# Loading the first activations and weight panels of a decoder layer from two DMA queues instead of one

## The chip, the cores and the metric

The kernel runs on the 8 cores of one Trainium2 chip, each with its own instruction streams for TensorE (PE in the profile), VectorE (DVE), ScalarE (ACT), GpSimd (POOL) and SyncE (SP). The metric is the device time of the slowest core in microseconds; lower is better. The cores do not exchange data in this kernel.

## The reference

One decoder layer on 512 tokens of width 1024, in fp32. Cut to what matters:

```python
hn = _rmsnorm(h, g_pre_mix[l])
proj = hn @ w_in[l]
(nq, nkc, nvc, nks, nvs, nkw, nvw, ngate, dq, dk, dv, hq, hf, hi, hg) = jnp.split(proj, split_pts, axis=-1)
o_nsa = _nsa(...)      # three-branch sparse attention, with compressed keys and values from nkc, nvc
o_dil = _dilated(...)  # dilated sliding windows
o_hg = _hgrn2(hq, hf, hi, hg, lower_bounds[l])   # gated linear recurrence
mix = jnp.concatenate([o_nsa, o_dil, o_hg], axis=-1) @ w_out[l]
h = h + _rmsnorm(mix, g_post_mix[l])
u = jnp.square(jax.nn.relu(_rmsnorm(h, g_pre_mlp[l]) @ w_up[l]))
h = h + _rmsnorm(u @ w_down[l], g_post_mlp[l])
gate = jax.nn.sigmoid(_rmsnorm(h, g_ple[l]) @ w_ple_gate[l])
h = h + (p[l] @ w_ple_proj[l]) * gate
```

## The kernel before

Each core owns 64 tokens. It computes keys, values and recurrence inputs for all tokens up to its own (padded to 512 columns) and the rest for its own tokens alone. All weights come as 59 panels of 128 x 2048 fp32, 1 MB each, used in one fixed order. SyncE streams them into a ring of buffers: `load(n)` waits until the buffer's last user is through and issues one transfer.

The first stage, which the change touches, is the projection of x with two panels at once, P_HF (forget logits of the recurrence) and P_KCV (compressed keys and values). The contraction over 1024 is done in 8 tiles of 128 rows, numbered 0 to 7. The host has put x (transposed) and the two panels side by side, so that for each tile 512 columns of x (part 0) and 512 columns of weights (part 1) lie together. The buffer is `front`, [128, 8 tiles, 2 parts, 512], fp32, and it is loaded in six pieces (`PIECES`): tile 0 as `first[0]` (x) and `first[1]` (weights), 256 KB each with 2 KB to a partition; tiles 1, 2 and 3 as `ones_in[0..2]`, 512 KB each with 4 KB to a partition; tiles 4, 5 and 6, 7 as `twos_in[0..1]`, 1 MB each with 8 KB to a partition. Each piece has a semaphore `front_in[i]`.

PE multiplies in a rounded format, so each fp32 operand is split in two parts, high and low, and each product is three matmuls (`three`, lines 903 to 905). For each tile:

- ScalarE rounds x, scaled by the norm's gain (`x_round`, line 414: Xhi), and the weights (`both_hi`, line 409: W0), and squares x for the norm (`square`, line 404).
- VectorE subtracts for the low parts (`x_rest`, line 639: Xlo; `both_lo`, line 634: W1) and adds the squares up (`add_square`, line 646).
- PE does 12 matmuls for both panels (tiles 0 to 3), then P_HF's 6 for tiles 4 to 7, with P_KCV's between and behind them.

The order on ScalarE and VectorE is written out by hand, and both engines work through it strictly in order: x_round(0), both_hi(0), x_round(1), both_hi(1), square(0), x_round(2), both_hi(2), square(1), x_round(3), both_hi(3), square(2), square(3), x_round(4), x_round(5), both_hi(4), and so on. PE waits for `x_lo` and `lo_first` ahead of each tile; before tile 4 for `lo_first` of 5. While it waits for tile 0 it multiplies ones 18 times (line 954), 36 instructions, as a warm-up.

The gain vector `gpre` (4 KB, 32 bytes to each of 128 partitions) is the only transfer that ScalarE issues; it is needed by ScalarE and VectorE before tile 0. Behind it ScalarE waits for a constant, does a small Sqrt (line 398, with its table load), and waits for gpre:

```python
act.dma_start(gpre_s, gpre).then_inc(S["gain_in"], 16)
act.wait_ge(S["ones_set"], 1)
nc.scalar.activation(st[:, 59:60], eps[:, 0:1], ACT.Sqrt)
act.wait_ge(S["gain_in"], 16)
```

All other transfers are SyncE's: the pieces of the front (lines 328, 330, 333), then `load(P_HI)` and the constants `cst` (160 KB), then P_HQ and the other panels in order, with small tables between them. After the front stage PE projects its own tokens with P_HQ, P_HG and P_GT (line 935), and so through the layer; the last panels are those of the gate (line 1378).

Of the kernel before, what the change touches and what calls it, by code (L numbers as in the profile page):

```python
# [19 lines left out]
SEQ, DM, DFF, PLE = 512, 1024, 4096, 256  # L20
# [100 lines left out]
def build(nc, first, ones_in, twos_in, xo, pt, wst, gpre, gvec, gpost, pos, w2, ctab, lmask, cst, out):  # L121
# [3 lines left out]
    with ctx:  # L125
# [3 lines left out]
        def sem(name):  # L129
            return ctx.enter_context(nc.semaphore(name))  # L130
# [20 lines left out]
        def view(a, n):  # L151
            return arena[:, a:a + n]

        ring = [view(take(PAN), PAN) for _ in range(SLOTS)]
        front = view((SLOTS - 1) * PAN, KT * 2 * SEQ).rearrange("p (k a t) -> p k a t", a=2, t=SEQ)
# [89 lines left out]
        front_in = [sem(f"front_in{n}") for n in range(7)]  # L245
# [28 lines left out]
        def w_hi(n, a, b):  # L274
            return W0[:, SPLIT.index(n) % NBUF, a:b]
# [16 lines left out]
        def width(n):  # L292
            return KT * GW if n == P_GT else PAN
# [5 lines left out]
        PIECES = ((0, 1), (1, 2), (2, 3), (3, 4), (4, 6), (6, 8))  # L299
# [3 lines left out]

        block = ctx.enter_context(nc.Block())

        @block.sync
        def _(sp):
            def load(n):
                s = slot_of[n]
                if before[n] is not None:  # L310

                    if before[n] in SPLIT:
                        sp.wait_ge(S["lo_done"], SPLIT.index(before[n]) + 1)
                    else:
                        sp.wait_ge(S["w_used"], before[n] + 1)
                elif s == SLOTS - 1:
                    sp.wait_ge(S["x_own"], 1)
                elif s >= SLOTS:

                    n0, value = FREED[s - SLOTS]  # L320
                    sp.wait_ge(S[n0], value)
                if len(ring[s].shape) == 2:
                    sp.dma_start(ring[s][:, 0:width(n)], wst[n - P_HQ, :, 0:width(n)]).then_inc(raw_in[s], 16)
                else:
                    sp.dma_start(ring[s], wst[n - P_HQ].rearrange("p (h c) -> p h c", h=2)).then_inc(raw_in[s], 16)

            for h in range(2):
                sp.dma_start(front[:, 0, h, :], first[h]).then_inc(front_in[(0, 6)[h]], 16)
            for i in range(1, 4):
                sp.dma_start(front[:, i, :, :], ones_in[i - 1].rearrange("p (a t) -> p a t", a=2)).then_inc(front_in[i], 16)  # L330
            for i in range(4, 6):
                a, b = PIECES[i]
                sp.dma_start(front[:, a:b, :, :], twos_in[i - 4].rearrange("p (k a t) -> p k a t", a=2, t=SEQ)).then_inc(front_in[i], 16)
            load(P_HI)
            sp.dma_start(consts, cst).then_inc(S["const_in"], 16)
            for n in (P_HQ, P_HG, P_GT, P_K, P_Q, P_Q + 1, P_Q + 2, *range(P_C0, N_PANELS)):
                if n == FIRST_IN[3]:

                    sp.wait_ge(S["row_ev"], 8)
                    sp.dma_start(XO, xo).then_inc(S["late_in"], 16)  # L340
                load(n)
                if n == P_GT:

                    sp.dma_start(masks, lmask).then_inc(S["mask_in"], 16)
                    sp.dma_start(pos_s, pos).then_inc(S["small_in"], 16)
                    sp.dma_start(w2s, w2).then_inc(S["small_in"], 16)
                    sp.dma_start(gvec_s, gvec).then_inc(S["small_in"], 16)
                    sp.dma_start(ptr, pt).then_inc(S["ptr_in"], 16)
                if n == FIRST_IN[0] - 1:

                    sp.wait_ge(S["tr_mm"], 2)
                    sp.wait_ge(S["ad_done"], 1)
                    sp.dma_start(tab, ctab).then_inc(S["tab_in"], 16)
                if n == FIRST_IN[0]:

                    for a in range(2):
                        sp.dma_start(gpost_s[a], gpost[:, a, :]).then_inc(S["late_in"], 16)

            for q in range(4):
                c = slice(q * P, (q + 1) * P)  # L360
                sp.wait_ge(S["o_done"], q + 1)
                sp.dma_start(out[:, c], G[:, c]).then_inc(S["out_sent"], 16)
            sp.wait_ge(S["out_sent"], 64)
# [13 lines left out]
        def _(act):  # L377
# [7 lines left out]
            def hi(n):  # L385
# [7 lines left out]
                    act.wait_ge(S["w_used"], SPLIT[k - NBUF] + 1)  # L393
                nc.scalar.activation(w_hi(n, 0, PAN), ring[s], ACT.Copy).then_inc(S["hi_done"], 1)  # L394

            act.dma_start(gpre_s, gpre).then_inc(S["gain_in"], 16)
            act.wait_ge(S["ones_set"], 1)
            nc.scalar.activation(st[:, 59:60], eps[:, 0:1], ACT.Sqrt)
            act.wait_ge(S["gain_in"], 16)
# [1086 lines left out]
```

## Time and profile before

| | us |
|---|---|
| median of 3 runs | 223.27 (222.41 to 223.43) |
| the profiled execution, its own time | 221.23 |
| span of its slowest core, 2 (first to last instruction) | 219.4 |
| spans of all 8 cores | 217.7 to 219.4 |
| PE busy in that span | 212.8 (97%) |
| VectorE, ScalarE busy | 87.4, 81.0 |
| data moved by the core, mean rate | 66.35 MB, 302 GB/s |

The times in rows of the trace are from the start of the span on core 2. The profiled execution's own time is 1.8 us longer than the span. A matmul's time in the rows is longer than the step from one to the next, as they overlap in the array.

### The profile page before, as it was taken

Reading aid. Unit: us, or ns where it says so; the run is one execution under the profiler, and the core shown is the slowest. Engines: PE = TensorE matmul, PEld = TensorE weight load, DVE = VectorE, ACT = ScalarE, POOL = GpSimd, SP = SyncE. Lnnn points to the kernel's source line nnn. Section 1 sums busy time; section 2 is a strip of 40 time slices with the busy share of each in tenths; the row PEclk is TensorE's granted clock in tenths of the full one; section 3 lists DMA queues with packets and bytes.
Section 4 is the critical chain, followed back from the end, with each engine's and each line's share of the span. In section 5 each row is a group of like instructions: output and inputs, shape, how many; then the busy total and the mean of one; then the engine's idle time right before and its main releaser. Section 6 shows DMA issues by size and latency. Waiting matters only on the chain.

```text
span 219.4 us, 3697 instructions; the slowest of 8 cores (217.7 to 219.4 us)
## 1 busy us (share of the span) xinstructions
PE 212.8 (97%) x1581; PEld 140.9 (64%) x1581; DVE 87.4 (40%) x183; ACT 81.0 (37%) x132; POOL 1.1 (1%) x10
## 2 busy tenths in 40 slices
PE   8899999999999999999999989999999999999994
PEld 8687779986977677796776868353333333333783
DVE  1389479996797241481953130040010010000422
ACT  4399589764320573334424340311011020000151
POOL 2000000000000000000000000000000000000000
PEclk9999999999999999999999999999999999999998
DMA  6999999999998599999099999999999999999971
GB/s 130 286 342 322 300 307 334 345 340 339 348 336 296 163 254 317 345 348 369 39 258 304 302 349 330 358 329 335 348 354 345 342 339 307 314 293 369 340 268 48
DMA packets 13184, 66.35 MB, mean 302 GB/s; under 512 B 1648, under 2 KB 2800, under 8 KB 7408
## 3 DMA queue, kind: packets, MB, share of 16 engines
q1 hardware_dynamic: 13024, 66.11, 91.1%
q8 instruction: 12, 0.20, 0.5%
q14 instruction: 4, 0.03, 0.1%
q10 hardware_dynamic: 144, 0.00, 0.0%
HBM read 65.85 MB, written 0.26 MB: 301 GB/s over the span
## 4 chain that ended last, share of the span: by engine, by line
PE 81%; DMA 16%; DVE 1%; ACT 1%; issue 1%; SPq 0%
PE bank L903 13%; PE bank L1329 13%; DMA arena<-wst 12%; PE bank L905 12%; PE bank L904 12%; PE bank L1226 9%; PE bank L935 4%; PE bank L1039 3%; DMA arena<-ones_in 3%; PE bank L1087 1%; PE bank L1113 1%; PE bank L1103 1%; PE bank L1378 1%; PE bank L948 1%; PE bank L1275 1%; PE bank L1018 1%
## 5 line engine op out<-in xcount | busy, mean ns | idle before, releaser
L903 PE MATMUL bank<-Xhi,W 128*128 128x512 f32 (+1 forms) x80 | 30.6, 383 | 1.0 <-DVE W L634 1.0
L1226 PE MATMUL bank<-arena 128*64 128x512 f32 x136 | 30.6, 595 | 0.8 <-issue 0.8
L905 PE MATMUL bank<-Xhi,W 128*128 128x512 f32 (+1 forms) x80 | 29.4, 367 | 0.0
L904 PE MATMUL bank<-Xlo,W 128*128 128x512 f32 (+1 forms) x80 | 29.3, 367 | 0.0
L903 PE MATMUL bank<-W,Xhi 128*128 128x256 f32 (+1 forms) x64 | 23.0, 359 | 0.0
L905 PE MATMUL bank<-W,Xlo 128*128 128x256 f32 (+1 forms) x64 | 21.6, 338 | 0.0
L904 PE MATMUL bank<-W,Xhi 128*128 128x256 f32 (+1 forms) x64 | 21.5, 336 | 0.0
L1226 PEld LDWEIGHTS bank<-arena 128*64 128x64 f32 x136 | 9.4, 137 | 17.9 <-issue 17.4
L903 PEld LDWEIGHTS bank<-Xhi,W 128*128 128x128 f32 x80 | 15.1, 188 | 5.5 <-issue 1.4
L859 DVE TENSOR_TENSOR arena<-bank,arena 128x256 f32<-128x256 f32 x2 | 0.8, 425 | 41.3 <-ACT arena L573 41.3
L905 PEld LDWEIGHTS bank<-Xhi,W 128*128 128x128 f32 x80 | 15.1, 189 | 2.6
L904 PEld LDWEIGHTS bank<-Xlo,W 128*128 128x128 f32 x80 | 15.1, 189 | 2.5 <-issue 0.2
L1329 PE MATMUL bank<-arena 128*64 128x512 f32 x64 | 14.7, 598 | 0.0
L1329 PE MATMUL bank<-late,arena 128*64 128x512 f32 x64 | 14.2, 592 | 0.0
L622 DVE TENSOR_TENSOR W<-arena,W 128x2048 fp32r<-128x2048 f32 x6 | 13.7, 2283 | 0.1
L903 PEld LDWEIGHTS bank<-W,Xhi 128*128 128x128 f32 x64 | 12.2, 190 | 1.9 <-issue 1.1
L905 PEld LDWEIGHTS bank<-W,Xlo 128*128 128x128 f32 x64 | 12.1, 190 | 1.4
L394 ACT ACTIVATE W<-arena 128x2048 fp32r<-128x2048 f32 x6 | 11.5, 1909 | 3.9 <-PE bank L905 3.4
L904 PEld LDWEIGHTS bank<-W,Xhi 128*128 128x128 f32 x64 | 12.2, 191 | 0.8
L573 ACT ACTIVATE arena<-bank 128x512 f32<-128x512 f32 x2 | 1.2, 597 | 26.4 <-PE bank L1226 26.4
L1329 PEld LDWEIGHTS bank<-late,arena 128*64 128x64 f32 x64 | 4.6, 137 | 9.1 <-issue 9.1
L880 DVE TENSOR_SCALAR arena<-bank,arena 128x512 f32<-128x512 f32 x2 | 1.5, 751 | 20.5 <-PE bank L1329 20.5
(223 smaller groups left out, 291.4 us busy)
## 6 DMA issues: line engine op xcount, KB each, us to landing
arena<-wst SPq DMA_DIRECT2D x42, 1024.0 KB, 19.4
late<-wst SPq DMA_DIRECT2D x14, 1024.0 KB, 20.4
arena<-twos_in SPq DMA_DIRECT2D x2, 1024.0 KB, 13.2
arena<-ones_in SPq DMA_DIRECT2D x3, 512.0 KB, 8.8
arena<-ctab SPq DMA_DIRECT2D x1, 1424.0 KB, 9.8
arena<-first SPq DMA_DIRECT2D x2, 256.0 KB, 3.1
arena<-gpost SPq DMA_DIRECT2D x2, 256.0 KB, 8.4
arena<-xo SPq DMA_DIRECT2D x1, 256.0 KB, 12.5
```

What stands on the lines that cost most here:

```text
L394: nc.scalar.activation(w_hi(n, 0, PAN), ring[s], ACT.Copy).then_inc(S["hi_done"], 1)
L622: V2.tensor_tensor(w_lo(n, 0, PAN), ring[slot_of[n]], w_hi(n, 0, PAN).bitcast(fp32), ALU.subtract).then_inc(S["lo_done"], 1)
L903: mm(dst, a[0], b[0], start=start, stop=False)
L904: mm(dst, a[0], b[1], start=False, stop=False)
L905: return mm(dst, a[1], b[0], start=False, stop=stop)
L935: ins = mm(dst[r, 0:w], X2[:, k, :], ring[slot_of[n]][:, k * w:(k + 1) * w], start=(k < 2), stop=(k >= KT - 2))
L948: ins = mm(dst[:, n * OWN:(n + 1) * OWN], src[:, n * P:(n + 1) * P], scale, start=True, stop=True)
L1018: ins = mm(bank[4 + lev // 4][r, o:o + HGC], KD7[r, c], QD7[r, c], start=True, stop=True)
L1039: ins = mm(bank[2 + b][o:o + 2 * NC, 0:HID], CT[b][:, m, :, :].rearrange("p k n -> p (k n)"), ring[slot_of[n + m // 8]][:, (m % 8) * HID:( ...
L1087: mm(bank[4][r, :], QT[r, g, :], T[r, 0, :], start=True, stop=True)
L1226: ins = mm(dst[half * OWN:(half + 1) * OWN, :], x, cols_of(n, o, o + 512), start=start, stop=stop)
L1329: ins = mm(bank[up_banks[h][b]][half * OWN:(half + 1) * OWN, :], XL[:, k, :], cols_of(n, c, c + 512), start=(i == 0), stop=(i == KT - 1))
```

## The change

SyncE keeps `first[0]`, `ones_in[0]` and `twos_in[0]`, and goes on with `load(P_HI)`. ScalarE now issues `first[1]` ahead of gpre, and behind gpre `ones_in[1]`, `ones_in[2]` and `twos_in[1]`, all ahead of its wait for the constant and its Sqrt. Destinations, semaphores and all that consumes the data stay as they are.

```diff
+        def single(queue, i):
+            queue.dma_start(front[:, i, :, :], ones_in[i - 1].rearrange("p (a t) -> p a t", a=2)).then_inc(front_in[i], 16)
+
+        def double(queue, i):
+            a, b = PIECES[i]
+            queue.dma_start(front[:, a:b, :, :], twos_in[i - 4].rearrange("p (k a t) -> p k a t", a=2, t=SEQ)).then_inc(front_in[i], 16)
+
         @block.sync
...
-            for h in range(2):
-                sp.dma_start(front[:, 0, h, :], first[h]).then_inc(front_in[(0, 6)[h]], 16)
-            for i in range(1, 4):
-                sp.dma_start(front[:, i, :, :], ones_in[i - 1].rearrange("p (a t) -> p a t", a=2)).then_inc(front_in[i], 16)
-            for i in range(4, 6):
-                a, b = PIECES[i]
-                sp.dma_start(front[:, a:b, :, :], twos_in[i - 4].rearrange("p (k a t) -> p k a t", a=2, t=SEQ)).then_inc(front_in[i], 16)
+            sp.dma_start(front[:, 0, 0, :], first[0]).then_inc(front_in[0], 16)
+            single(sp, 1)
+            double(sp, 4)
             load(P_HI)
             sp.dma_start(consts, cst).then_inc(S["const_in"], 16)
...
+            act.dma_start(front[:, 0, 1, :], first[1]).then_inc(front_in[6], 16)
             act.dma_start(gpre_s, gpre).then_inc(S["gain_in"], 16)
+            single(act, 2)
+            single(act, 3)
+            double(act, 5)
             act.wait_ge(S["ones_set"], 1)
             nc.scalar.activation(st[:, 59:60], eps[:, 0:1], ACT.Sqrt)
             act.wait_ge(S["gain_in"], 16)
```

## Rows read from the trace of the kernel before

**Rows 1.** The page, busy time, share of the span and instructions of the engines

```profile
PE 212.8 (97%) x1581; PEld 140.9 (64%) x1581; DVE 87.4 (40%) x183; ACT 81.0 (37%) x132; POOL 1.1 (1%) x10
```

**Rows 2.** Waits of PE: who for whom, us in total, times, longest

```profile
PE bank L903 <- DVE W L634: 1.0, 1, 1.0
```

**Rows 3.** The chain that ended last, in order: start us, us, what

```profile
1.65 6.66 DMA arena<-ones_in
...
10.59 0.47 PE bank L903
...
186.64 27.41 DMA arena<-wst
```

**Rows 4.** Busy time by windows: us, engines, PE clock, DMA share, GB/s

```profile
104.00:108.00 4.00, 4.00 (x23) 3.34 (x22) 3.86 (x10) 2.00 (x3) 0.00 (x0) 1.00 0.19 80
```

**Rows 5.** Waits of SyncE's queue from 97 to 131 us

```profile
SPq L323 <- DVE W L622: 25.2, 2, 14.9
```

**Rows 6.** Timeline of ScalarE: start us, us, line, operation [idle before <-releaser]

```profile
3.89 0.72 ACT L414 ACTIVATE Xhi<-arena 128x512 fp32r<-128x512 f32 x1 [1.22 <-DMA arena<-gpre]
...
8.34 0.72 ACT L414 ACTIVATE Xhi<-arena 128x512 fp32r<-128x512 f32 x1 [3.21 <-DMA arena<-ones_in]
...
10.98 0.73 ACT L414 ACTIVATE Xhi<-arena 128x512 fp32r<-128x512 f32 x1 [0.88 <-DMA arena<-ones_in]
...
12.65 0.71 ACT L414 ACTIVATE Xhi<-arena 128x512 fp32r<-128x512 f32 x1
...
18.21 1.34 ACT L414 ACTIVATE Xhi<-arena 128x512 fp32r<-128x512 f32 x2
```

**Rows 7.** Timeline of TensorE and VectorE in the front stage

```profile
1.03 5.81 PE L954 MATMUL bank<-arena 128*128 128x128 f32 x36 [1.03 <-POOL arena L368]
...
5.39 0.68 DVE L634 TENSOR_TENSOR W<-arena,W 128x512 fp32r<-128x512 f32 x1
...
6.59 0.48 PE L903 MATMUL bank<-Xhi,W 128*128 128x512 f32 x1
...
18.87 0.19 PEld L903 LDWEIGHTS bank<-Xhi,W 128*128 128x128 f32 x1 [0.26 <-DVE W L634]
```

**Rows 8.** Single DMA issues: engine, KB, us from issue to landing

```profile
arena<-first SPq DMA_DIRECT2D x1, 256.0 KB, 2.9
arena<-gpre ACTq DMA_DIRECT2D x1, 4.0 KB, 3.1
arena<-ones_in SPq DMA_DIRECT2D x1, 512.0 KB, 9.6
arena<-twos_in SPq DMA_DIRECT2D x1, 1024.0 KB, 14.6
arena<-wst SPq DMA_DIRECT2D x1, 1024.0 KB, 16.2
```

**Rows 9.** Timeline of SyncE: when ones_in[2], twos_in[1] and P_HI are issued

```profile
2.59 0.43 SPq L330 DMA_DIRECT2D arena<-ones_in  x1
...
3.60 0.89 SPq L333 DMA_DIRECT2D arena<-twos_in  x1
...
4.53 0.74 SPq L323 DMA_DIRECT2D arena<-wst  x1
```

**Rows 10.** DMA queues: packets, MB, share; whole span for one, 2.5 to 3.0

```profile
q10 hardware_dynamic: 144, 0.00, 0.0%
...
q1 hardware_dynamic: 84, 0.16, 93.3%
q10 hardware_dynamic: 85, 0.00, 9.5%
```

**Rows 11.** Busy time by windows in the front stage, as in rows 4

```profile
0.00:16.60 16.60, 14.57 (x74) 12.71 (x75) 7.46 (x12) 10.11 (x17) 1.15 (x10) 1.00 0.88 250
4.00:5.00 1.00, 1.00 (x10) 1.00 (x9) 0.27 (x1) 1.00 (x2) 0.00 (x0) 1.00 0.26 25
10.60:18.80 8.20, 8.20 (x36) 6.64 (x36) 6.96 (x11) 7.82 (x13) 0.00 (x0) 1.00 0.99 331
```

## The prediction

> **What bounds the kernel now.** I began with the page: TensorE is busy for 97% of the span [rows 1]. Its longest wait on another engine's work is 1.0 us, ahead of a matmul of the front stage [rows 2]. So PE runs almost without a break, and whatever it loses at the start is in the end. The chain of waits says the same from the other side: it leaves the transfer of ones_in[0] (issued at 1.65, 6.66 us long), enters PE at 10.59 and stays on PE's chain until 186.64; its last long piece is a weight panel, issued then and in 27.41 us later [rows 3]. That DMA end is no cushion. The queue almost runs dry at 104 to 108 us (80 GB/s) [rows 4], because SyncE waits for slots until VectorE, itself behind PE, has split a panel (14.9 and 10.3 us, 25.2 in all [rows 5]), and streams from then on. If PE is late, so is the stream. I therefore carry a shift of PE at the front to the end one for one.
>
> The change touches only the front, so next I read that stage. ScalarE starts tile 0 at 3.89, after gpre, and tile 1 at 8.34 and tile 2 at 10.98, both after an ones_in transfer; tile 3 follows at 12.65 without a wait [rows 6]. PE's first matmul comes at 6.59, when the warm-up is through, though VectorE had finished its part at 6.07 (5.39 + 0.68); the first weight load of tile 4 comes at 18.87, after 0.26 us for VectorE [rows 7]. All pieces travel in SyncE's queue in the order of need: ones_in[0] lands at 8.31, ones_in[2] at 12.2 (2.59 + 9.6), twos_in[1] at 18.2 (3.60 + 14.6), then panel P_HI at 20.7 (4.53 + 16.2) [rows 8, 9]. I use this as a clock of bytes: 1.05 MB (first, ones_in[0]) are in at 8.3, 1.57 MB at 10.95 (tile 2's wait), 2.1 MB at 12.2, the 4.19 MB of the whole front at 18.2, 5.24 MB at 20.7. The share of the slowest of the 16 engines is in it.
>
> **How two queues share.** Before the change ScalarE's queue (q10) carries only gpre, beside SyncE's (q1). gpre is 4 KB and lands 3.1 us after its issue; first[0], issued beside it, is 256 KB and lands after 2.9 us [rows 8]. A transfer of 1/64 the bytes took longer. The packets show why: gpre is 144 packets, that is one for each of 128 partitions and 16 more, 9 on each of 16 engines; first[0], with 128 partition rows too, has as many. From 2.5 to 3.0 us q10 had 85 packets (next to no bytes) and q1 84 [rows 10]. So the queues take turns packet by packet, whatever the packets' size. A row, and so a packet, is 2 KB in first, 4 KB in ones_in, 8 KB in twos_in and in a panel.
>
> **The change, part by part.**
>
> Order in the queues. Each transfer has 9 packets on an engine, so the turns pair the n-th transfer of SyncE with the n-th of ScalarE: first[0] with first[1]; ones_in[0] with gpre; twos_in[0] with ones_in[1]; P_HI with ones_in[2]; the constants with twos_in[1].
> - first[0] and first[1] are both in after 0.5 MB, as now: about 4.4 us.
> - gpre, now at the head, goes behind first[1] and takes turns with ones_in[0]: both are in at about 8.3. ScalarE and VectorE wait for gpre before tile 0. So tile 0 starts at 8.35 and not at 3.89, and its first matmul, 2.70 us behind in this trace (6.59 - 3.89, of which 0.4 is the warm-up, so 2.3), at 10.65 and not 6.59: 4.1 us later. The four more issues on ScalarE ahead of its table load (0.43 each, as SyncE's third of ones_in [rows 9]: 1.7 us) are hidden under this wait; with gpre early (in at 4.3, as it is issued 0.43 later) they would start tile 0 at some 4.5.
> - Tile 1 is there at once. One tile is 12 matmuls; the 36 of 10.60 to 18.80 take 8.2 us, 2.73 a tile [rows 11]. PE does tiles 0 to 2 from 10.65 to 18.9; ones_in[1] is in after 2.6 MB, about 13.7, tile 2's operands 2.2 later (as for tile 0) at 15.9; PE needs them at 16.1 and doesn't wait.
> - ones_in[2] is in when first, ones_in, twos_in[0] and P_HI are: 4.19 MB, the same bytes as now the whole front, so 18.2 instead of 12.2. This is the step that decides. It gets every second packet, half as large as P_HI's.
>
> The sum. From tile 3's start on ScalarE to the first matmul of tile 4 there are 6.22 us (18.87 - 12.65) of ScalarE and VectorE work in fixed order [rows 6, 7]. With tile 3 at 18.2, tile 4 starts at 18.2 + 6.22 = 24.4, against 18.87: 5.6 us later. PE would be ready for it at 18.9 + 2.73 = 21.6, or, if tile 3 is ready at 20.4, at 23.1; it waits either way. twos_in[1], after 5.4 MB at some 21.5, is needed when ScalarE reaches tile 6, now 18.21 [rows 6], then 5.6 later at 23.8: hidden. From tile 4 on everything runs as now. The profiled execution took 221.23 us, 1.8 beside its span of 219.4: it becomes 226.8. It lies 2.0 below the median of the runs, so I carry the 5.6 over: 223.27 + 5.6 = 228.9.
>
> Bounds of this term: 4.15 MB had moved by 16.6 (250 GB/s from 0) [rows 11], 1.6 before the slowest engine's share was in; without that lag it is 4.0 us (227.3). Above, I add 0.9 us, half of what the cores' spans differ by (217.7 to 219.4): 229.8. I take 5.6, as the lag was there for every piece.
>
> One thing speaks for a gain at the same place: the transfers stop almost wholly from 4.0 to 5.0 us (25 GB/s) [rows 11], between first and the bulk of ones_in. If a second queue fills it, all front times fall by up to 1 us; nothing in the rows says that it would.
>
> The other weighing is of issue time. ones_in[0] is issued at 1.65 and would be one place earlier in SyncE's queue, 0.43 us [rows 9]; its 6.66 us to landing [rows 3] are mostly a wait behind other bytes. The Trainium skill (DMA: Bandwidth & Descriptors, section "Issuing engines are not separate DMA queues") says that transfers of the sync, scalar and gpsimd queues run on the same 16 engines and interleave, and that issuing from several only saves the issue time. By that rule alone the change would be worth 0.43 us at most; the interleaving it speaks of agrees with the packets counted here.
>
> **Rivals.**
> - gpre slips through early (its packets go on while ones_in[0]'s first ones stand still in the hole at 4 to 5 us). Then tile 0 starts at 4.5 and its matmuls at about 6.8; ones_in[0] is paired with ones_in[1], in at 1.57 MB: 10.95. Tile 1 then starts on PE 2.28 later (8.31 to 10.59 now), at 13.2 instead of 10.59, and PE-bound tile 4 at 13.2 + 3 x 2.73 = 21.4: 2.5 us later, 225.8. Against it: the turns in [rows 10].
> - Only issue time changes: the pieces come in SyncE's order as now because the panels behind them wait their turn. 0.43 us gained at ones_in[0], 222.8: no change that can be measured. For it: landings are now far apart from issues, so order is all; against it: P_HI's issue moves up from 4.53 by the four that leave SyncE, and nothing holds it back.
> - Faster: the second queue fills the hole, ones_in[0] lands 1.0 us or more earlier with gpre ahead of it, and PE's waits of 1.0 and 0.26 us go: 222.0. It decides if gpre is in by 4.5 and ones_in[0] by 7.3. The warm-up's end caps it; no more than 1.3 us is there to be won.
> - Slower still: PE, idle from 6.8 (1.03 + 5.81 [rows 7]) to 10.7, falls from 2.4 to 1.2 GHz. Against it stands only that the granted clock is 1.00 behind the idle microsecond of now [rows 2, 11], a quarter of that gap. Tiles 0 and 1 at half pace cost 5.5 us more; of this the 2.8 that PE would wait for tile 4 is cover, so 2.7 more: 231.6. One tile at half pace is hidden.
>
> **How the numbers follow.** Chances: the forecast 0.62; gpre early 0.15; issue time only 0.12; faster 0.05; lower clock 0.06. What this kernel's measurement can tell from no change is about 0.5%, 1.1 us. Faster by more: 0.05. Within: 0.12. Slower by more: 0.62 + 0.15 + 0.06 = 0.83. The forecast alone has 227.3 to 229.8. To leave out no more than 2 in 10 the range goes down to the second case, with a microsecond below it for the hole, and up to a partly paid clock: 224.8 to 230.5.
>
> **What would show it.** Right: ScalarE's first Xhi operation ends a wait for gpre near 8.3; gpre's landing takes some 7 us; ones_in lands last at 17 to 18.5 with the wait ahead of ScalarE's tile 3; VectorE idles there; PE's waits in the front grow to some 6 us; the first L935 matmul, now at 30.9, is at 36.5, and all later stages are shifted by the same amount. Wrong: gpre in by 4.5 (then the second case), ones_in[2] in by 13 (then the queues don't alternate in packets for large ones), or a stream after 108 us that makes up for the late start, against [rows 4].

## The result, and the profile after

The changed kernel took 229.26 us in the median of all its executions, against 222.91 us for the kernel before on the same chip: a ratio of 1.0274, with a 95% interval of 1.0245 to 1.0304. It is slower, by some 6 us. Run again on another chip it took 226.41 us, at a ratio of 1.0237 (1.0192 to 1.0281). Executions in which some of the cores ran disturbed at a lower clock are left out of all ratios, and the profile shown here as that of after is the one of the repeated run, which was undisturbed. Chips differ by about 1%, so kernels are compared by ratios, and cores of one kernel with each other.

Lines of the helpers have moved by 7: L414 of before (the rounding of x on ScalarE) is L421, L634 (the low part of W on VectorE) is L641, L639 (the low part of x) is L646, L903 to L905 (the matmuls of the front) are L910 to L912, L935 is L942, L954 is L961.

The page of core 2 of the changed kernel: busy time, share of the span and instructions, as in [rows 1].

```profile
PE 212.7 (95%) x1581; PEld 141.2 (63%) x1581; DVE 87.3 (39%) x183; ACT 80.7 (36%) x132; POOL 1.1 (1%) x10
```

PE does the same work, 212.7 us beside 212.8; what has grown is its idle time. Its waits and ScalarE's in the first 45 us of the same core (engine, line, waited for: us in total, times, longest):

```profile
PE bank L910 <- DVE W L641: 5.5, 3, 3.4
...
ACT Xhi L421 <- DMA arena<-ones_in: 5.1, 2, 3.0
...
ACT Xhi L421 <- DMA arena<-gpre: 3.4, 1, 3.4
```

The one wait of 1.0 us of [rows 2] has become three, 5.5 us together. VectorE is named as the releaser, but it stands behind ScalarE, and ScalarE stands behind two transfers. Its timeline on that core names them tile by tile (start us, us, line, operation, idle before and releaser), as in [rows 6]:

```profile
8.64 0.72 ACT L421 ACTIVATE Xhi<-arena 128x512 fp32r<-128x512 f32 x1 [3.38 <-DMA arena<-gpre]
...
9.78 0.71 ACT L421 ACTIVATE Xhi<-arena 128x512 fp32r<-128x512 f32 x1
...
13.66 0.73 ACT L421 ACTIVATE Xhi<-arena 128x512 fp32r<-128x512 f32 x1 [2.13 <-DMA arena<-ones_in]
...
18.42 0.72 ACT L421 ACTIVATE Xhi<-arena 128x512 fp32r<-128x512 f32 x1 [2.99 <-DMA arena<-ones_in]
...
23.83 1.32 ACT L421 ACTIVATE Xhi<-arena 128x512 fp32r<-128x512 f32 x2
```

These are tiles 0, 1, 2, 3 and 6. Tile 0 waits for gpre until 8.64 instead of 3.89, tile 3 for ones_in[2] until 18.42 instead of 12.65; tile 6, the first of twos_in[1], waits for nothing. PE on the same core, as in [rows 7], with the first matmul of the own half as the last line:

```profile
1.02 6.53 PE L961 MATMUL bank<-arena 128*128 128x128 f32 x36 [1.02 <-POOL arena L371]
10.98 0.47 PE L910 MATMUL bank<-Xhi,W 128*128 128x512 f32 x1 [3.42 <-DVE W L641]
...
20.68 0.47 PE L910 MATMUL bank<-Xhi,W 128*128 128x512 f32 x1 [1.30 <-DVE W L641]
...
24.45 0.50 PE L910 MATMUL bank<-Xhi,W 128*128 128x512 f32 x1 [0.80 <-DVE W L641]
...
36.47 1.73 PE L942 MATMUL bank<-arena 128*64 128x256 f32 x14
```

Tile 0 comes at 10.98, tile 3 at 20.68, tile 4 at 24.45. From tile 4 on PE runs through; the own half starts at 36.47, where it started at 30.9 before.

What the transfers did: DMA issues of this core (engine, KB, us from issue to landing), as in [rows 8], and below them the packets of both queues from 9 to 13 us (packets, MB, share), as in [rows 10].

```profile
arena<-ones_in SPq DMA_DIRECT2D x1, 512.0 KB, 7.2
arena<-first SPq DMA_DIRECT2D x1, 256.0 KB, 4.8
arena<-first ACTq DMA_DIRECT2D x1, 256.0 KB, 5.4
arena<-gpre ACTq DMA_DIRECT2D x1, 4.0 KB, 7.4
```

```profile
q1 hardware_dynamic: 126, 0.90, 70.0%
q10 hardware_dynamic: 122, 0.43, 33.0%
```

ones_in[0] and gpre are both issued at 1.18 and land 0.2 us apart, 512 KB beside 4 KB. From 9 to 13 us twos_in[0] (SyncE) and ones_in[1] (ScalarE) are under way: nearly equal counts of packets, twice the bytes in the queue whose rows are twice as long.

Last, the chain that ended last, in order of time (start us, us, what), first of core 2, then of core 1, which is the slowest at 224.6 us; it answers to [rows 3].

```profile
2.15 16.25 DMA arena<-ones_in
18.42 0.73 ACT Xhi L421
...
24.45 0.50 PE bank L910
...
36.54 4.03 PE bank L942 x48
```

```profile
1.19 8.08 DMA arena<-gpre
9.29 0.73 ACT Xhi L421
10.13 0.75 DVE Xlo L646
10.88 0.61 DVE W L641
11.63 0.77 PE bank L910
```

On core 2 the chain goes from ones_in[2] through tile 3 to tile 4. On core 1 it comes from gpre and stays on PE from the first matmul at 11.63 on. The two chains are level, and the section on the reasons comes back to that.

The shift is carried on behind the front. The stream, all but dry from 104 to 108 us in [rows 4], is now dry at 110 to 114, behind the same waits of SyncE, 14.9 us the longest and 25.2 together as in [rows 5] (busy time by windows; waits of the same core):

```profile
110.00:114.00 4.00, 4.00 (x23) 3.37 (x22) 3.83 (x10) 2.34 (x4) 0.00 (x0) 1.00 0.11 45
```

```profile
SPq L330 <- DVE W L629: 25.2, 2, 14.9
```

At the very end core 2 gets a part of it back. In the kernel before, the first and the last piece of its gate projection (L1378 there; start us, us, line, operation) were

```profile
207.65 1.97 PE L1378 MATMUL bank<-arena 128*64 128x128 f32 x32
...
214.09 2.33 PE L1378 MATMUL bank<-arena 128*64 128x128 f32 x32
```

The last piece had to wait for the last weight panel (in at 214.04, the DMA of [rows 3]), and the granted clock was 0.90 in this stage, which took 8.8 us. In the changed kernel the chain stays on PE there (L1385; pieces of the chain as above) and the stage takes 7.4 us:

```profile
213.24 2.81 PE bank L1385 x48
...
216.15 4.44 PE bank L1385 x80
```

The last panel lands at 218.05, 4.0 us later than before, where the front is 5.6 later. From the first matmul of the own half to the end of the span it is 188.5 us on core 2 before and 187.1 now; on cores 1 and 4 to 7 it is 187.1 to 187.5 in both kernels.

### The profile page after: what moved, and what is told of

Read it like the earlier page. It is cut to its first block, busy times and chain, and to the rows that moved or that the text cites. A ratio compares the mean times of both kernels' runs of the same rounds, so it can differ in the third digit from the quotient of the medians.

```text
span 249.8 us, 3697 instructions; the slowest of 8 cores (225.2 to 249.8 us)
## 1 busy us (share of the span) xinstructions
PE 239.8 (96%) x1581; PEld 160.0 (64%) x1581; DVE 87.4 (35%) x183; ACT 80.7 (32%) x132; POOL 1.2 (0%) x10
## 4 chain that ended last, share of the span: by engine, by line
PE 93%; DMA 3%; DVE 1%; ACT 1%; issue 0%; ACTq 0%; DVEq 0%
PE bank L1233 15%; PE bank L910 14%; PE bank L911 13%; PE bank L912 13%; PE bank L1336 12%; PE bank L942 5%; PE bank L1046 3%; DMA arena<-gpre 3%; PE bank L1385 3%; PE bank L1282 2%; PE bank L1094 1%; PE bank L1120 1%; PE bank L1110 1%; PE bank L955 1%; PE bank L1025 1%; PE bank L1061 1%
## 5 line engine op out<-in xcount | busy, mean ns | idle before, releaser
L910 PE MATMUL bank<-Xhi,W 128*128 128x512 f32 (+1 forms) x80 | 34.6, 432 | 3.9 <-DVE W L641 3.9
L911 PE MATMUL bank<-Xlo,W 128*128 128x512 f32 (+1 forms) x80 | 33.4, 417 | 0.0
L912 PE MATMUL bank<-Xhi,W 128*128 128x512 f32 (+1 forms) x80 | 33.3, 416 | 0.0
L1233 PE MATMUL bank<-arena 128*64 128x512 f32 x136 | 32.5, 626 | 0.7 <-issue 0.7
L910 PE MATMUL bank<-W,Xhi 128*128 128x256 f32 (+1 forms) x64 | 25.2, 393 | 0.0
L910 PEld LDWEIGHTS bank<-Xhi,W 128*128 128x128 f32 x80 | 18.0, 225 | 8.9 <-DVE Xlo L646 4.1
L911 PE MATMUL bank<-W,Xhi 128*128 128x256 f32 (+1 forms) x64 | 23.6, 368 | 0.0
L912 PE MATMUL bank<-W,Xlo 128*128 128x256 f32 (+1 forms) x64 | 23.6, 368 | 0.0
L911 PEld LDWEIGHTS bank<-Xlo,W 128*128 128x128 f32 x80 | 18.0, 225 | 3.0 <-issue 0.3
L912 PEld LDWEIGHTS bank<-Xhi,W 128*128 128x128 f32 x80 | 18.0, 225 | 3.1
L1336 PE MATMUL bank<-arena 128*64 128x512 f32 x64 | 16.6, 665 | 0.0
L910 PEld LDWEIGHTS bank<-W,Xhi 128*128 128x128 f32 x64 | 14.0, 219 | 2.2 <-issue 1.3
L912 PEld LDWEIGHTS bank<-W,Xlo 128*128 128x128 f32 x64 | 14.0, 219 | 1.4
L911 PEld LDWEIGHTS bank<-W,Xhi 128*128 128x128 f32 x64 | 14.1, 220 | 0.8
L629 DVE TENSOR_TENSOR W<-arena,W 128x2048 fp32r<-128x2048 f32 x6 | 13.7, 2284 | 0.0
L397 ACT ACTIVATE W<-arena 128x2048 fp32r<-128x2048 f32 x6 | 11.4, 1908 | 4.3 <-PE bank L912 4.3
L942 PE MATMUL bank<-arena 128*64 128x256 f32 (+1 forms) x96 | 11.5, 402 | 0.0
L646 DVE SCALAR_TENSOR_TENSOR Xlo<-arena,Xhi 128x512 fp32r<-128x512 f32 x8 | 5.8, 748 | 15.4 <-ACT Xhi L421 15.4
## 6 DMA issues: line engine op xcount, KB each, us to landing
arena<-ones_in ACTq DMA_DIRECT2D x2, 512.0 KB, 14.9
```

The lines of the kernel that those rows point to most:

```text
L629: V2.tensor_tensor(w_lo(n, 0, PAN), ring[slot_of[n]], w_hi(n, 0, PAN).bitcast(fp32), ALU.subtract).then_inc(S["lo_done"], 1)
L646: V2.scalar_tensor_tensor(out=Xlo[:, k, :], in0=XT[:, k, :], scalar=gpre_s[:, k:k + 1], in1=Xhi[:, k, :].bitcast(fp32), op0=ALU.mult, op1= ...
L910: mm(dst, a[0], b[0], start=start, stop=False)
L911: mm(dst, a[0], b[1], start=False, stop=False)
L912: return mm(dst, a[1], b[0], start=False, stop=stop)
L942: ins = mm(dst[r, 0:w], X2[:, k, :], ring[slot_of[n]][:, k * w:(k + 1) * w], start=(k < 2), stop=(k >= KT - 2))
```

## The experiments

**The changed kernel again.**

> The changed kernel again, for a profile with all cores undisturbed and as the neighbour of the next runs. Both theories: 229.3 against 222.9 before (ratio 1.026 to 1.030). In the profile gpre lands beside ones_in[0] (about 8.0), ones_in[1] beside twos_in[0] (about 13.6), ones_in[2] beside P_HI (about 18.4).

Measured: ratio 1.0237 (1.0192 to 1.0281), own half at 35.1 to 37.5 us on the eight cores. Its profile is the one above.

**The same order of bytes in one queue.** SyncE issues everything, in the order in which the turns of two queues deliver it:

```diff
             sp.dma_start(front[:, 0, 0, :], first[0]).then_inc(front_in[0], 16)
+            sp.dma_start(front[:, 0, 1, :], first[1]).then_inc(front_in[6], 16)
             single(sp, 1)
+            sp.dma_start(gpre_s, gpre).then_inc(S["gain_in"], 16)
             double(sp, 4)
+            single(sp, 2)
             load(P_HI)
+            single(sp, 3)
             sp.dma_start(consts, cst).then_inc(S["const_in"], 16)
+            double(sp, 5)
...
-            act.dma_start(front[:, 0, 1, :], first[1]).then_inc(front_in[6], 16)
-            act.dma_start(gpre_s, gpre).then_inc(S["gain_in"], 16)
-            single(act, 2)
-            single(act, 3)
-            double(act, 5)
```

> All loads of the front back in SyncE's queue, none issued by ScalarE, but written there in the order in which the two queues served them: first[0], first[1], ones_in[0], gpre, twos_in[0], ones_in[1], P_HI, ones_in[2], the constants, twos_in[1]. Theory (it is the order of the bytes, which two queues that take turns by packets bring about): as slow as the change, 229 (228 to 230), tile 4 on PE at 24 to 25 us. Rival A (two queues in themselves cost: the 16 engines lose time in switching, or ScalarE's issues hold it up): with one queue most of it comes back, 224 or less. Rival B (it is the lower TensorE clock after the longer idle time): slow too, 229, with a granted clock under 1 in 8 to 25 us.

Measured: 226.44 us, in one execution, beside 226.41 for the changed kernel on the same chip. ScalarE's tile 3 on core 3 of this kernel waits until 17.75, and PE there has the waits of the changed kernel (start us, us, operation, idle before):

```profile
10.44 0.47 PE L910 MATMUL bank<-Xhi,W 128*128 128x512 f32 x1 [3.10 <-DVE W L641]
...
20.01 0.47 PE L910 MATMUL bank<-Xhi,W 128*128 128x512 f32 x1 [1.16 <-DVE W L641]
...
23.77 0.50 PE L910 MATMUL bank<-Xhi,W 128*128 128x512 f32 x1 [0.76 <-DVE W L641]
```

On this kernel's slowest core, 2, PE has one wait of 5.0 us ahead of its first matmul, a mean clock of 0.985 and no wait behind it, as on core 1 of the changed kernel. The second queue is not needed for the loss; the order of the bytes is enough.

**P_HI held back until ones_in[2] is in.**

```diff
             double(sp, 4)
+            sp.wait_ge(front_in[3], 16)
             load(P_HI)
```

> The change, and SyncE waits for ones_in[2] before it issues P_HI and all behind it. Theory: ones_in[2] then follows twos_in[0] and ones_in[1] without P_HI beside it and lands after 3.15 MB, at about 15 and not 18.4; gpre is late as in the change (8.0), so that PE, starting at 10.4, runs tiles 0 to 3 almost without a break to 21.4: 2.5 us later than before, 225.4 (224.7 to 226.2). Rival C (gpre alone is the cause): 229.3 as the change. Rival A: 229.3 as the change.

Measured: ratio 1.0202 (1.0081 to 1.0324). ones_in[2] lands at 13.7 to 15.9, and on ScalarE no tile behind tile 2 waits. The cores then fall into two groups. Spans and mean granted clock of cores 0 to 3 of this kernel:

```profile
core 0: 219.8 us, clock 1.000
core 1: 222.7 us, clock 0.992
core 2: 223.0 us, clock 0.992
core 3: 219.6 us, clock 1.000
```

On cores 0, 3, 5 and 6 PE is idle for 1.7 to 2.5 us ahead of its first matmul, keeps the clock of 2.4 GHz (1.00), and the own half starts at 32.5 to 32.8 us. On cores 1, 2 and 7 it is idle for 4.0 to 4.6 us and comes back at 1.2 GHz. Core 1, by windows (us, busy time of PE, PEld, DVE, ACT, POOL, then PE clock, DMA share, GB/s):

```profile
11.00:14.00 3.00, 2.67 (x6) 2.15 (x7) 1.45 (x3) 0.90 (x2) 0.00 (x0) 0.50 1.01 324
14.00:17.00 3.00, 3.00 (x14) 2.48 (x13) 1.42 (x3) 2.18 (x4) 0.00 (x0) 0.95 1.01 332
```

There the own half starts at 35.6 to 36.1 (core 4, which stood 3.4 us and kept its clock, lies between at 33.9). So taking P_HI out of the way gives back some 3.5 us on a core that keeps its clock, from 36.1 in the mean of the changed kernel's cores to 32.6, and next to nothing on one that does not, and the slowest core sets the time.

**gpre ahead of first[1] on ScalarE.**

```diff
-            act.dma_start(front[:, 0, 1, :], first[1]).then_inc(front_in[6], 16)
             act.dma_start(gpre_s, gpre).then_inc(S["gain_in"], 16)
+            act.dma_start(front[:, 0, 1, :], first[1]).then_inc(front_in[6], 16)
```

> The change, with gpre ahead of first[1] in ScalarE's queue. Theory: gpre lands with first[0], about 4, and first[1] now takes turns with ones_in[0], in at 8.0; tile 0 starts on ScalarE at about 5 (behind the issues and the table load) and on PE at 9.5; ones_in[2] is still beside P_HI at 18.4 and decides, so tile 4 stays at 24.5: 229.0 (228.3 to 229.8). Rival C (gpre alone is the cause): 224 or less. Rival A: 229.3.

Measured: ratio 1.0219 (1.0111 to 1.0328), not to be told from the changed kernel. DMA issues of core 2 of this kernel (KB, us from issue to landing):

```profile
arena<-first SPq DMA_DIRECT2D x1, 256.0 KB, 3.1
arena<-first ACTq DMA_DIRECT2D x1, 256.0 KB, 6.9
arena<-gpre ACTq DMA_DIRECT2D x1, 4.0 KB, 3.3
```

gpre is early again, and its turn has gone to first[1], which now shares with ones_in[0]. ScalarE rounds tile 0 at 4.92, the first matmul comes at 9.61, and ones_in[2] still sets tile 4 (17.77 on ScalarE, 23.80 on PE).

**Only P_HI ahead of ones_in[2], in one queue.** The kernel before, with the last pieces of SyncE's queue in another order, here written with the helpers of the change (`single(sp, 3)` is ones_in[2], `double(sp, 5)` twos_in[1]); gpre stays early on ScalarE:

```diff
             single(sp, 2)
-            single(sp, 3)
             double(sp, 4)
-            double(sp, 5)
             load(P_HI)
-            sp.dma_start(consts, cst).then_inc(S["const_in"], 16)
+            single(sp, 3)
+            double(sp, 5)
+            sp.dma_start(consts, cst).then_inc(S["const_in"], 16)
```

> SyncE's queue alone, gpre early on ScalarE as before the change; the only difference from the kernel before is the order of the last pieces: P_HI ahead of ones_in[2], the constants behind twos_in[1]. Theory (what costs the time is that ones_in[2] comes behind P_HI's bytes): tile 0 on ScalarE at 3.9 and PE's first matmul at 6.6 as before; ones_in[2] lands at 17 to 18.5, tile 4 starts on PE at about 24.4, the first own-half matmul (L935 before) at 35.5 to 36.5; ratio to the kernel before 1.020 to 1.025, the whole loss of the change. Rival (the late gpre and the late first matmul cost the time): tile 4 less than 1 us late, ratio 1.000 to 1.003.

Measured: ratio 1.0267 (1.0203 to 1.0332): this one exchange costs as much as the whole change. ScalarE's tiles 1 and 3 on core 2 of this kernel, and PE's tile 3:

```profile
8.30 0.72 ACT L421 ACTIVATE Xhi<-arena 128x512 fp32r<-128x512 f32 x1 [2.95 <-DMA arena<-ones_in]
...
18.51 0.72 ACT L421 ACTIVATE Xhi<-arena 128x512 fp32r<-128x512 f32 x1 [6.62 <-DMA arena<-ones_in]
```

```profile
20.77 0.47 PE L910 MATMUL bank<-Xhi,W 128*128 128x512 f32 x1 [4.51 <-DVE W L641]
```

The front starts as before (first matmul at 6.6 to 7.3), and the new wait stands in one piece ahead of tile 3. The own half came at 37.0 to 38.4 and not at 35.5 to 36.5: a wait in one piece (3.9 to 5.7 us on the cores) was followed by a lower clock, 0.54 of the full one on core 2 from 21 to 24 us. On that core tile 3 at 18.51, with the changed kernel's 6.03 us to tile 4 and 12.02 from there to the own half, gives 36.6, and 37.1 came: most of the loss is the order, the rest the clock. The changed kernel splits the wait in three on its core 2.

**Only gpre late.** The order of the kernel before, gpre behind ones_in[0] in SyncE's queue:

```diff
             single(sp, 1)
+            sp.dma_start(gpre_s, gpre).then_inc(S["gain_in"], 16)
             single(sp, 2)
...
-            act.dma_start(gpre_s, gpre).then_inc(S["gain_in"], 16)
```

> The order of the kernel before with SyncE's queue alone, but gpre behind ones_in[0] in it: only the late first matmul of the change. Theory: gpre in at about 8.3, first matmul at about 10.5, then PE is the bound of the front: tile 4 at 10.5 + 4 x 2.73 = 21.4 and not 18.9, so +2.5 us, ratio 1.011. Where the granted clock falls in PE's idle stretch of some 4 us ahead of the first matmul, up to 3 us more on that core (own half at 33 on cores that keep the clock, at about 36 on those that lose it), ratio up to 1.022. Rival (the whole loss is the late first matmul): own half at 36 on all cores at clock 1.00, ratio 1.024.

Measured: ratio 1.0186 (1.0108 to 1.0263). Two cores of eight keep the clock, with spans of 220.2 and 220.7 us and the own half at 33.1 and 33.2; the six others have 222.4 to 225.0 us, clocks of 0.985 to 0.992 and the own half at 35.0 to 36.9. Core 4 of this kernel by windows, as above:

```profile
11.00:14.00 3.00, 2.81 (x7) 2.28 (x8) 2.90 (x6) 3.00 (x7) 0.00 (x0) 0.50 0.97 341
14.00:17.00 3.00, 3.00 (x9) 2.35 (x8) 2.90 (x6) 3.00 (x7) 0.00 (x0) 0.50 0.98 306
```

**The same with a longer warm-up**, so that PE hardly stops ahead of its first matmul:

```diff
-WARM = 18
+WARM = 34
```

> The kernel with gpre late in SyncE's queue (b2_gpre_late) with 34 instead of 18 warm-up products, which end at some 9.8 us, so that PE is idle for about 1 us and not 2.5 to 4.3 ahead of its first matmul at 10.2 to 11.2. Theory (what that kernel lost beyond the late first matmul is the granted clock after the idle stretch): clock 1.00 to 20 us on all cores, own half at 32.7 to 33.7 on every core, ratio 1.010 to 1.013. Rival (the spread of its cores came from something else, as late pieces): own half at 35 to 36 on some cores as before, ratio 1.018.

Measured: ratio 1.0153 (1.0129 to 1.0177). The interval overlaps that of the kernel without it, so the ratio alone tells little; the cores do. All eight have a clock of 0.999 or 1.000, spans of 220.5 to 222.4 us and the own half at 33.4 to 34.1. Core 4 of this kernel at the same stretch:

```profile
11.00:14.00 3.00, 3.00 (x16) 2.50 (x15) 2.87 (x6) 3.00 (x7) 0.00 (x0) 1.00 0.98 325
```

The warm-up ended at 10.3 to 11.4 us and not at 9.8, and on six cores the first matmul follows it with no pause in the rows. Why the ratio lies above 1.010 to 1.013 is only in part known: the slowest core, 0, is none of these six (PE was idle for 0.8 us there) and lost time at the end, with 188.4 us from the first own matmul on and waits of 0.2 and 0.5 us for the last panels, where the others took 187.1 to 187.6.

**The changed kernel with the longer warm-up** (the same edit).

> The changed kernel with the same longer warm-up. Theory (the wait of ScalarE's tile 3 for ones_in[2] decides, and a low clock in tiles 0 and 1 is hidden ahead of it): own half at 35 to 37 as without, ratio 1.024 to 1.027. Rival (a part of the loss is the clock after PE's idle stretch ahead of the first matmul): ratio 1.015 to 1.02.

Measured: ratio 1.029 (1.0265 to 1.0314), clocks of 0.996 to 1.000 on all cores, the own half at 34.8 to 37.1. With the clock kept the changed kernel is no faster: what a low clock costs there is hidden ahead of tile 4.

**Two queues in the order of need.** SyncE carries the x half of each piece (its x columns, `half(sp, i, 0)`) and ScalarE its weights half, and a small transfer (gvec, gpre) stands at the head of each queue:

```diff
+            sp.dma_start(gvec_s, gvec).then_inc(S["small_in"], 16)
+            for i in range(6):
+                half(sp, i, 0)
...
             act.dma_start(gpre_s, gpre).then_inc(S["gain_in"], 16)
+            half(act, 0, 1)
...
+            for i in range(1, 6):
+                half(act, i, 1)
```

> Two queues, but with the bytes in the order of need: SyncE carries the x half of each piece and ScalarE its weights half, with gvec beside gpre at the heads. Theory (two queues cost nothing when taking turns keeps the order of need): gpre in by 4.5, ones_in[0] at 8.3, ones_in[2] at 12 to 12.5, own half at 30.5 to 31.5; ratio 0.995 to 1.005. Rival (two queues in the same stretch cost transfer time by themselves): the pieces land later by some 2 us or more, ratio 1.01 to 1.025. A third way (a second queue fills the hole of the transfers at 4 to 5 us): ones_in[0] at 7.3, ratio 0.995.

Measured: ratio 1.0106 (1.007 to 1.0142), the own half at 31.6 to 35.7. That misses the theory and lies at the low end of what the rival expected. ones_in[2] is complete at 12.0 to 13.7 and twos_in[1] at 19.4 to 22.4, so the order is restored and most of the loss gone; gpre is in by 3.4, but first only at 6.5 to 8.9, and ScalarE waits for it.

**The same halves from SyncE's queue alone** (ScalarE keeps gpre).

> The twelve halves of b3_halves, all from SyncE's queue in the order of need. If the halved rows (and the further issues) are what cost 1.1%: ratio 1.007 to 1.014 again, ones_in[2] complete at 13 to 14, twos_in[1] at 20 to 22. If two queues are: 0.998 to 1.004, ones_in[0] complete at 8.0 to 8.7.

Measured, on another chip: ratio 1.0073 (1.0047 to 1.01): the interval overlaps that of the two queues. ones_in[2] is complete at 11.5 to 13.0, first at 6.1 to 7.2, twos_in[1] at 19.8 to 21.1. Most of what the halves cost thus comes with one queue too; that two queues cost anything by themselves is not shown.

**Two queues, pieces split by partitions**, so that rows keep their size:

```diff
-                queue.dma_start(front[:, i, part, :], ones_in[i - 1][:, part * SEQ:(part + 1) * SEQ])...
+                r = slice(part * 64, part * 64 + 64)
+                queue.dma_start(front[r, i, :, :], ones_in[i - 1][r].rearrange("p (a t) -> p a t", a=2))...
```

> Two queues in the order of need, as in b3_halves, but each piece split by partitions and not by columns, so that its rows keep their size (4 KB in ones_in, 8 KB in twos_in) and the count of packets that of the kernel before. If the 1.1% of b3_halves come from the halved rows (more packets for the same bytes): ratio 0.998 to 1.004, ones_in[0] complete at 8.0 to 8.5. If they come from two queues in the same stretch (the second queue's half lands behind the first's): ones_in[0] complete at 9 to 10 again, ratio 1.007 to 1.014.

Measured: ratio 1.0244 (1.0212 to 1.0275), which neither way expected. Core 2 from 12 to 20 us by windows, in this kernel, in the one with halves by columns on two queues, and in the kernel before:

```profile
12.00:20.00 8.00, 7.43 (x33) 5.54 (x31) 4.82 (x8) 5.02 (x9) 0.00 (x0) 1.00 1.02 263
```

```profile
12.00:20.00 8.00, 7.98 (x36) 6.27 (x34) 6.23 (x10) 5.62 (x9) 0.00 (x0) 1.00 0.99 318
```

```profile
12.00:20.00 8.00, 8.00 (x36) 6.41 (x36) 7.79 (x12) 8.00 (x14) 0.00 (x0) 1.00 0.99 334
```

The DMA engines are as busy as ever and move 263 GB/s and not 334. On five cores (1, 2, 3, 5 and 7) the mean clock fell too, to 0.990 to 0.992, so the ratio is not the price of the rate alone.

**Can another queue fill the hole of the transfers at 4 to 5 us?** The kernel before, with a load of 4 KB of ones_in[0] behind gpre:

```diff
             act.dma_start(gpre_s, gpre).then_inc(S["gain_in"], 16)
+            act.dma_start(scratch[:, 0:8], ones_in[0][:, 0:8]).then_inc(S["touch_in"], 16)
```

> The kernel before, and ScalarE issues a 4 KB load of the first columns of ones_in[0] behind gpre. It asks whether the hole of the transfers at 4 to 5 us is the wait of the first access to ones_in, which the other queue could take while first still streams. If so, ones_in[0] lands at about 7.3 instead of 8.3, PE's waits ahead of tiles 0 and 1 shrink, ratio 0.995. If the hole is something else (a count of bytes or of descriptors): landings as before, ratio 1.000 (0.998 to 1.002).

Measured: 225.7 us, in one execution, with one core (of 223.9 us) on which ones_in[0] came at 11.1; the others have 217.7 to 221.3. On those seven ones_in[0] lands at 7.8 to 9.5, against 7.9 to 8.9 on the cores of before, and first[1] at 4.6 to 5.9 against 4.2 to 5.0. Nothing came earlier, so the guess behind it has no support; the time itself is inconclusive.

## Why the prediction was right

**Turns, packet by packet: right.** ScalarE's queue had 720 packets, five transfers of 144, and from 9 to 13 us the queues moved 126 and 122 packets. The pairs landed as named, on core 2: ones_in[0] at 8.4 and gpre at 8.6 (predicted 8.3), ones_in[1] at 13.6 (13.7), ones_in[2] at 18.4 (18.2; 17.1 to 19.4 on the cores); twos_in[1] came at 22.4 (21.5) and was hidden, as named. That core 2 agrees so closely is partly luck, as first came up to 1.8 us later there than assumed: on the four cores where it came by 4.8 (0, 3, 5 and 7), gpre was in at 7.1 to 7.3 and ones_in[2] at 17.1 to 18.0.

**Tile 0 late, 10.65: right in the size; it does not set the end on core 2, and does on core 1.** The first matmul came at 10.98 on core 2, and at 9.5 to 11.6 on the eight. first was expected at 4.4 and landed at 5.6 and 6.2 on core 2 (3.9 to 6.8 on the cores). This term was mis-sized by up to 2.4 us. Tile 0 waited for gpre and not for it, but where it came late (6.2 to 6.8 on cores 1, 2, 4 and 6) gpre came late as well, at 8.1 to 9.3.

**Tile 2 does not wait: right on core 2, wrong on four cores** (0, 3, 5 and 7), where the first matmul came early, at 9.5 to 9.6, and PE then stood 0.2 to 0.7 us ahead of tile 2. It was hidden under the next wait.

**ones_in[2] decides: right.** From tile 3 on ScalarE to tile 4 on PE it took 24.45 - 18.42 = 6.03 us (6.22 in the sum), and tile 4 began at 24.45 (24.4), the own half at 36.47 (36.5). One queue in the same order has the same time; P_HI ahead of ones_in[2] alone costs as much; gpre early, with first[1] late in its place, takes nothing back.

**Carried one for one: right as far as the gate, wrong at the end of core 2.** The dry stretch of the stream has moved with PE, and the waits of SyncE are the same to a tenth. But the DMA end, of which the prediction said that it is no cushion, was one of 1.4 us on the core that had been the slowest: 5.6 us at its own half are 4.2 at the end of its span (219.4 to 223.6). The slowest core is now core 1, whose own half starts a microsecond later than that of core 2, and from slowest core to slowest core it is 5.2 us in the two profiles (219.4 to 224.6). The sum's 5.6 us are 2.5% of 223.27, and the two measurements of the change are 2.4% and 2.7%; that it comes so near owes something to luck, as the cushion at the end and a slowest core with a later front are two misses of about a microsecond with opposite signs.

**The rivals.** Only issue time: refuted, ones_in[2] came 6 us later. The Trainium skill (DMA: Bandwidth & Descriptors, section "Issuing engines are not separate DMA queues") says that transfers of several queues share the 16 engines and interleave, and that a second issuer only saves issue time. The trace agrees on the first part, 126 packets beside 122; on the second the one-queue run agrees in that the second queue gained nothing (226.44 beside 226.41 us), but the interleaving put the bytes in another order, and that cost 2.4 to 2.7%. gpre early: not seen, it landed at 7.1 at the earliest. The hole filled: seen in part. From 4 to 5 us core 2 moved 211 GB/s where it had 25 in [rows 11]:

```profile
4.00:5.00 1.00, 1.00 (x6) 1.00 (x6) 0.00 (x0) 1.00 (x1) 0.00 (x0) 1.00 1.09 211
```

Also, ones_in[0] was in at 6.7 to 7.1 on cores 0, 3, 5 and 7, after 7.9 to 8.9 on the cores of before. But gpre landed beside it and not ahead, so no tile started earlier for it.

**The lower clock: too small a chance, and its price was wrong.** It was given 0.06 and priced at 2.7 us more. In the repeated run it came on cores 1 and 4, and core 1, where PE had been idle for 5.0 us, is the slowest. In eight of the nine executions behind the two ratios the slowest core has a mean clock of 0.985 to 0.993. Core 1 of the changed kernel by windows:

```profile
11.00:14.00 3.00, 2.37 (x6) 1.92 (x7) 1.75 (x3) 1.19 (x3) 0.00 (x0) 0.50 0.97 332
14.00:17.00 3.00, 3.00 (x9) 2.32 (x8) 1.64 (x3) 1.76 (x3) 0.00 (x0) 0.50 1.02 338
17.00:20.00 3.00, 3.00 (x14) 2.47 (x13) 0.32 (x1) 0.58 (x1) 0.00 (x0) 0.91 0.98 311
```

The prediction let tiles 0 and 1 run at half pace from end to end, 5.5 us. The clock came back at some 17.5 us (0.09 of the last window's 3 us, doubled, is 0.5 us), 5.9 us after the first matmul at 11.63, and half of 5.9 is a loss of 2.9. That is the 2.8 of cover which the prediction found ahead of tile 4. So the chain of core 1 runs through gpre and the slow tiles and ends level with that through ones_in[2] (19.41 on core 1, plus 6.03, is 25.4 for tile 4). That they end level the prediction did not work out; that its number holds on such a core is luck. The kernel with the longer warm-up shows the same from the other side: clock kept, ratio 1.029. Two causes of equal length lie side by side here, and undoing one alone, as with P_HI held back, leaves 2% in place.

## What to carry to other kernels

Before loads are spread over two queues, write down which transfer each will take turns with: the queues alternate by packets, one row each, so a few KB take as long as half a MB beside them, and a bulk load that was last in one queue can come level with the piece that is needed next. Keep a small transfer that gates everything alone at the head of its queue, and bulk that nobody needs yet behind the last urgent piece of both queues. And when a late operand stops TensorE for several microseconds, allow for the tiles behind it at half the clock, but only for as long as the rows show it, and only beyond the next wait.

## What the runs showed of the hardware that was not expected

- Transfers of 64 partitions each, from two queues, moved 246 to 281 GB/s from 12 to 20 us on the eight cores with a DMA share of 1.00 to 1.05, where the kernel before had 312 to 334 GB/s. The Trainium skill (SBUF — State Buffer, section "Door 1: The DMA port swizzle (why `[64,N]` ≈ `[32,N]`)") says that a transfer's bandwidth depends on how many of the 16 ports its partitions reach, and by its table 64 partitions in a row reach 8. The runs agree in the direction; two halves on both sets of ports at once still lost a fifth, and which of them waited for which was not tried.
- PE's clock after a stop is no function of the stop's length alone, as these rows have it: in the changed kernel a stop of 3.4 and 3.5 us (cores 2 and 6) kept it, and one of 2.2 us (core 4) was followed by 0.51 from 11 to 14 us. What PE did ahead of the stop was the same list of instructions.
- The halves from one queue cost 0.7%, with first complete at 6.1 to 7.2 us (4.2 to 5.0 before) although nothing but 8 KB stood ahead of it in its queue and its rows are as long as before. So the loss cannot all be put down to halved rows; the 8 KB ahead and the doubled count of issues were not tried apart. Why the transfers almost stop at 4 to 5 us in the kernel before stays open.
